# MLP down projection in pairs of feature blocks as a two by two block product with seven products

### Which function is being tuned?

```python
def first_block(x, c, ...):
    ...
        h2 = modulate(rms_norm(x, g_pre_mlp[l]), sh2, sc2)
        ff = jnp.square(jax.nn.relu(h2 @ w_mlp_in[l])) @ w_mlp_out[l]   # 1024 -> 4096 -> 1024
        x = x + gt2[:, None, :] * rms_norm(ff, g_post_mlp[l])
    return x
...
def conv_gated_ffn(h, w_up, ffn_dw, ffn_dw_b, w_down):   # second block, 1024 -> 2 x 2816 -> 1024
    u = jnp.einsum("bsd,df->bsf", h, w_up)
    u = dwconv_centred(u, ffn_dw, ffn_dw_b)
    gate, val = u[..., :D_FF_2], u[..., D_FF_2:]
    return jnp.einsum("bsf,fd->bsd", jax.nn.gelu(gate, approximate=True) * val, w_down)
```

### What was edited?

The down projection of the MLP is done for seven pairs (28 of the 32 blocks of 128 hidden features) with the seven products of the feed-forward stage, in the same SBUF buffers and by the same helpers; the last four blocks are done as before. Per pair there are two up blocks ("even" and "odd", 256 features each) and P1 to P7, in the order `MLP_STEPS`. ScalarE makes the high part of the up slabs instead of GpSimd. The buffers cover the memory operands `mt_hi`, `mt_lo` and a part of `mem_k`, which are stored to DRAM ahead of the pairs and loaded back after them. The hardware loops of ScalarE and VectorE over the quarters are gone. The diff, cut to its core:

```diff
-FF1_Q = 4
+FF1_J = 4 * D // (2 * P)
+FF1_PAIRS = FF1_J // 2 - 1
...
+MLP_STEPS = ("P1", "even", "P7", "P6", "P2", "P5", "P4", "P3", "odd")
+MLP_LAST_STEPS = ("P1", "even", "P7", "odd", "P6", "P2", "P5", "P4", "P3")
+MLP_TILES = 2 * len(MLP_STEPS)
+MLP_DOWN = 4 + MLP_TILES * FF1_PAIRS
...
+EVEN_BANKS, ODD_BANKS, PRODUCT_BANKS = (1, 0), (5, 4), ((2, 6), (3, 7))
...
+            def down_pair(u, h, w, k):
+                if follows(u):
+                    down_tile(u - 1, "P7" if h == 0 else "P3", 1).wait_full(sp)
                 for c in range(2):
-                    column_block(wi, q * 1024 + 512 * c, 2)
-                for s in range(2):
-                    for c in range(2):
-                        load(raw4, wo[:, 8 * q + 4 * s:8 * q + 4 * s + 4, 512 * c:512 * c + 512])
+                    sp.dma_start(dn_raw[:, 2 * h + c].rearrange("p (k n) -> p k n", k=2),
+                                 w[:, k:k + 2, 512 * c:512 * c + 512]).then_inc(dn_loaded[h], 16)
+
+            def mlp_up(j):
+                load(raw8, wi[:, :, 256 * j:256 * j + 256])
+
+            for j in range(3):
+                mlp_up(j)
+            for m in range(MT):
+                for h in range(2):
+                    Tile(turned("memnt", m, h)).wait_taken(sp)
+            for j, a in enumerate((mt_hi, mt_lo)):
+                sp.dma_start(kept_mt[:, j], a[:].bitcast(F32).rearrange("p k n -> p (k n)")).then_inc(memory_kept, 16)
+            for j in range(2):
+                Tile(memory_tile(j)).wait_taken(sp)
+            sp.dma_start(kept_k, mem_k[:, 0:4].rearrange("p k n -> p (k n)")).then_inc(memory_kept, 16)
+            sp.wait_ge(memory_kept, 16 * 3)
+            for h in range(2):
+                down_pair(0, h, wo, 2 * h)
+            for i in range(FF1_PAIRS):
+                for j in (2 * i + 3, 2 * i + 4):
+                    if j < FF1_J:
+                        mlp_up(j)
+                if i + 1 < FF1_PAIRS:
+                    for h in range(2):
+                        down_pair(i + 1, h, wo, 4 * (i + 1) + 2 * h)
+            for c in range(2):
+                load(raw4, wo[:, 4 * FF1_PAIRS:4 * FF1_PAIRS + 4, 512 * c:512 * c + 512])
+            down_tile(FF1_PAIRS - 1, "P3", 1).wait_full(sp)
+            sp.wait_ge(mlp_joined, 2)
+            for j, a in enumerate((mt_hi, mt_lo)):
+                sp.dma_start(a[:].bitcast(F32).rearrange("p k n -> p (k n)"), kept_mt[:, j]).then_inc(mt_back, 16)
+            sp.dma_start(mem_k[:, 0:4].rearrange("p k n -> p (k n)"), kept_k).then_inc(k_back, 16)
...
+            SUMS = ((T1, T3, B11), (T3, B22, T3), (T2, B22, T1), (T4, B21, T2))
+
+            def weight_sum(u, k):
+                o, a, b = SUMS[k]
+                if k == 0:
+                    g.wait_ge(dn_loaded[0], 32 * (u + 1))
+                    if follows(u):
+                        down_tile(u - 1, "P5", 1).wait_full(g)
+                else:
+                    g.wait_ge(t_made, 4 * u + k)
+                if k == 1:
+                    g.wait_ge(dn_loaded[1], 32 * (u + 1))
+                g.tensor_tensor(dn_raw[:, o], dn_raw[:, a], dn_raw[:, b], ALU.subtract).then_inc(t_made, 1)
+
+            def split_up(j):
+                r = (S0["mlp"] + j) % RING
+                g.wait_ge(mlp_slab_hi, j - 1)
+                g.tensor_tensor(w_lo[:, r], w_raw[:, r], w_hi[:, r].bitcast(F32), ALU.subtract).then_inc(slab_split, 1)
+
+            for j in range(2):
+                split(S0["mlp"] + j)
+            for i in range(FF1_PAIRS):
+                weight_sum(i, 0)
+                split_down(i, B11)
+                split_up(2 * i + 2)
+                for k in (1, 2, 3):
+                    weight_sum(i, k)
+                split_down(i, T3)
+                if i == FF1_PAIRS - 1:
+                    split_up(2 * i + 3)
+                split_down(i, T2)
+                split_down(i, B21)
+                if i < FF1_PAIRS - 1:
+                    split_up(2 * i + 3)
+                for w in (T1, T4, B22):
+                    split_down(i, w)
...
-            def mlp_quarter(q):
-                t0 = T0["mlp"] + 16 * q
-                for c in range(2):
-                    if q == 0 and c == 0:
-                        features_by_halves(t0, "nt2")
+            LEFT, RIGHT = 0, 2 * P
+            ROWS_OF = {"P1": (hf_hi[:, 0], hf_lo[:, 0], LEFT), "P7": (hf_hi[:, 0], hf_lo[:, 0], RIGHT),
+                       "P2": (hf_hi[:, 1], hf_lo[:, 1], LEFT), "P4": (hf_hi[:, 1], hf_lo[:, 1], RIGHT),
+                       "P5": (s1_hi, s1_lo, 0), "P6": (s2_hi, s2_lo, 0), "P3": (s4_hi, s4_lo, 0)}
+
+            def product(u, name):
+                w = WEIGHT_OF[name]
+                pe.wait_ge(dn_split, len(DN_ORDER) * u + DN_ORDER.index(w) + 1)
+                wh, wl = (a.rearrange("p (k n) -> p k n", k=2) for a in (dn_hi(w), dn_lo[:, w]))
+                ah, al, c0 = ROWS_OF[name]
+                for m in range(2):
+                    t = down_tile(u, name, m)
+                    t.wait_free(pe)
+                    c = slice(c0 + m * P, c0 + m * P + P)
+                    for k in range(2):
+                        ins = mm3(t.ap[:], ah[:, k, c], al[:, k, c], wh[:, k], wl[:, k],
+                                  k == 0, k == 1)
+                    ins.then_inc(t.full, 1)
+
+            features_by_halves(T0["mlp"], "nt2", DC)
+            for i in range(FF1_PAIRS):
+                for step in MLP_STEPS if i < FF1_PAIRS - 1 else MLP_LAST_STEPS:
+                    if step in ("even", "odd"):
+                        narrow(mlp_tiles(2 * i + 2 + (step == "odd"))[0], ht_hi, ht_lo, True)
                     else:
-                        features(t0 + 4 * c, 2, ht_hi, ht_lo)
-                rows_of_1024(t0 + 8, lambda s: Tile(t0 + 4 * s + 3).wait_taken(pe), hq_hi, hq_lo,
-                             by_rows=q == FF1_Q - 1)
-
-            for q in range(FF1_Q):
-                mlp_quarter(q)
+                        if step in ("P1", "P6"):
+                            all_taken(mlp_tiles(2 * i + (step == "P6")))
+                        product(i, step)
+            all_taken(mlp_tiles(FF1_J - 2) + mlp_tiles(FF1_J - 1))
+            w = {}
+            for h, m in BY_ROWS:
+                if h not in w:
+                    w[h] = wv(slab(), 4)
+                tokens_tile(Tile(T0["mlp"] + MLP_DOWN + 4 * h + m), *w[h], 0, m, True, True, ht_hi, ht_lo)
+                if m == NT - 1:
+                    state["owed"] += 1
+            pe.wait_ge(mt_back, 16 * 2)
...
-            def relu_quarter(q, t0, i=None):
-                for m in range(DC + 1):
-                    if m < DC:
-                        t = Tile(t0 + m, i, 16)
-                        t.wait_full(act)
-                        act.wait_ge(part_f32, q * DC + DC + m - 1)
-                        st.done(act.activation(hr[:, m % 2], t.ap[:], ACT.Relu), hr_ready)
-                    if m:
-                        act.wait_ge(part_f32, q * DC + DC + m)
-                        st.done(act.copy(hq_hi[:, m - 1], Tile(t0 + m - 1, i, 16).ap[:]), part_hi)
-
-            with st.loop(FF1_Q - 1, {"part_hi": DC, "hr_ready": DC}) as i:
-                relu_quarter(i, T0["mlp"], i)
-            relu_quarter(FF1_Q - 1, T0["mlp"] + 16 * (FF1_Q - 1))
-            last = T0["mlp"] + 16 * (FF1_Q - 1) + 8
-            post_and_norm(1, last, "nt3", ht_hi, 0)
+            left, right = slice(0, 2 * P), slice(2 * P, T)
+
+            def cast_down(u, w):
+                if w == B11:
+                    act.wait_ge(dn_loaded[0], 32 * (u + 1))
+                    if follows(u):
+                        down_tile(u - 1, "P5", 1).wait_full(act)
+                else:
+                    act.wait_ge(t_made, 4 * u + {T1: 1, T3: 2, T2: 3, B21: 3, T4: 4, B22: 4}[w])
+                if w in (T1, T4):
+                    down_tile(u, "P1" if w == T1 else "P7", 1).wait_full(act)
+                st.done(act.copy(dn_hi(w), dn_raw[:, w]), dn_cast)
+
+            def mlp_slab(j):
+                n = S0["mlp"] + j
+                act.wait_ge(slab_loaded[n % RING], 16 * (n // RING + 1))
+                st.done(act.copy(w_hi[:, n % RING], w_raw[:, n % RING]), mlp_slab_hi)
+
+            def mlp_relu(j):
+                for c in range(2):
+                    t = Tile(mlp_tiles(j)[c])
+                    t.wait_full(act)
+                    if j:
+                        act.wait_ge(squared, 2 * (j - 1) + c + 1)
+                    st.done(act.activation(hr[:, c], t.ap[:], ACT.Relu), hr_ready)
+
+            def mlp_even(j):
+                tiles = [Tile(t) for t in mlp_tiles(j)]
+                if j:
+                    down_tile(j // 2 - 1, "P5", 1).wait_full(act)
+                for c in range(2):
+                    act.wait_ge(squared, 2 * j + c + 1)
+                    st.done(act.copy(a21[:, c], tiles[c].ap[:, right]), mlp_hi)
+                    st.done(act.copy(hf_hi[:, 0, c, left], tiles[c].ap[:, left]), mlp_hi)
```

(258 more changed lines are left out.)

46 lines of the change are left out of this document (20 added, 26 removed).

### What does the profiler show before the change?

The page is one execution under the profiler, slowest core; times in us unless marked ns, Lnnn a source line. Parts: engine busy times, 40 slices in busy tenths (PEclk is TensorE's granted clock), DMA queues, the critical chain, the costliest instruction groups (busy, mean ns, idle before and its releaser), DMA issues.

```text
span 1500.9 us, 18350 instructions
## 1 busy us (share of the span) xinstructions
PE 1459.0 (97%) x7071; PEld 1185.4 (79%) x7071; DVE 735.1 (49%) x1117; ACT 454.7 (30%) x928; POOL 922.9 (61%) x365
## 2 busy tenths in 40 slices
PE   3999999999999999999999999999999999999998
PEld 3888877778888888888898754689779888888886
DVE  6997156563741111212262877532416555455655
ACT  3101134342520110102142466543414423333214
POOL 1857553445755656656567997266244989788653
PEclk9999999999999999999999999999999999999999
DMA  9875221232323232232243200133023323232121
GB/s 351 298 275 190 97 84 58 83 113 84 113 99 112 84 106 91 96 101 86 84 148 113 84 29 1 56 106 120 28 85 125 128 85 113 85 112 85 57 91 78
DMA packets 94099, 162.59 MB, mean 108 GB/s; under 512 B 3597, under 2 KB 44481, under 8 KB 94017
## 3 DMA queue, kind: packets, MB, share of 16 engines
q1 hardware_dynamic: 90896, 155.20, 30.4%
q10 hardware_dynamic: 3121, 6.26, 1.3%
HBM read 159.35 MB, written 2.10 MB: 108 GB/s over the span
## 4 chain that ended last, share of the span: by engine, by line
PE 85%; DVE 9%; ACT 3%; DMA 2%; issue 1%; POOL 1%; DVEq 0%; SPq 0%; ACTq 0%; POOLq 0%
PE bank L819 26%; PE bank L821 25%; PE bank L820 25%; DVE bank L1903 2%; DMA ada_w<-in_w_ada 1%; DVE smx L2269 1%; DVE x L1899 1%; PE bank L1255 1%; PE bank L1312 1%; PE bank L1331 1%; DVE bank L1899 1%; PE bank L1091 1%; DVE m L1899 1%; ACT junk L1442 1%; PE bank L1103 1%
## 5 line engine op out<-in xcount | busy, mean ns | idle before, releaser
L692 POOL TENSOR_TENSOR w_lo<-w_raw,w_hi 128x2048 fp32r<-128x2048 f32 x111 | 517.4, 4662 | 9.2
L690 POOL TENSOR_SCALAR w_hi<-w_raw 128x2048 fp32r<-128x2048 f32 x111 | 215.9, 1945 | 469.6 <-DMA w_raw<-in_w_in 112.2
L819 PE MATMUL bank<-ht_hi,w_hi 128*128 128x512 f32 (+1 forms) x1200 | 442.8, 369 | 0.4 <-DVE ht_lo L1899 0.3
L821 PE MATMUL bank<-ht_lo,w_hi 128*128 128x512 f32 (+1 forms) x1200 | 440.1, 367 | 0.0
L820 PE MATMUL bank<-ht_hi,w_lo 128*128 128x512 f32 (+1 forms) x1200 | 440.0, 367 | 0.0
L819 PEld LDWEIGHTS bank<-ht_hi,w_hi 128*128 128x128 f32 x1200 | 226.5, 189 | 41.3 <-issue 2.7
L821 PEld LDWEIGHTS bank<-ht_lo,w_hi 128*128 128x128 f32 x1200 | 226.4, 189 | 37.0
L820 PEld LDWEIGHTS bank<-ht_hi,w_lo 128*128 128x128 f32 x1200 | 226.6, 189 | 36.8 <-issue 0.5
L1903 DVE SCALAR_TENSOR_TENSOR uc<-bank,par,uc 128x511 f32<-128x511 f32 x88 | 66.0, 750 | 128.1 <-ACT uc L1841 125.3
L1899 DVE TENSOR_TENSOR facc<-bank,facc 128x512 f32<-128x512 f32 x64 | 44.3, 692 | 115.0 <-PE bank L821 111.4
L821 PE MATMUL bank<-w_lo,hq_hi 128*128 128x512 f32 x256 | 99.6, 389 | 0.0
(11 more groups left out here) (299 smaller groups left out, 2222.1 us busy)
## 6 DMA issues: line engine op xcount, KB each, us to landing
w_raw<-in_w_in SPq DMA_DIRECT2D x27, 1024.0 KB, 5.1
ada_w<-in_w_ada SPq DMA_DIRECT2D x48, 512.0 KB, 7.1
w_raw<-in_w_up SPq DMA_DIRECT2D x22, 1024.0 KB, 4.9
w_raw<-in_w_mlp_in SPq DMA_DIRECT2D x16, 1024.0 KB, 5.4
w_raw<-in_w_mlp_out SPq DMA_DIRECT2D x16, 1024.0 KB, 5.0
w_raw<-in_w_out SPq DMA_DIRECT2D x8, 1024.0 KB, 5.0
w_raw<-in_w_mem_kv SPq DMA_DIRECT2D x8, 1024.0 KB, 5.2
dn_raw<-in_w_down SPq DMA_DIRECT2D x16, 512.0 KB, 4.8
```

What stands on the lines that cost most here:

```text
L690: g.tensor_scalar(w_hi[:, r], w_raw[:, r], 1.0, 1.0, ALU.mult, ALU.mult).then_inc(slab_hi, 1)
L692: g.tensor_tensor(w_lo[:, r], w_raw[:, r], w_hi[:, r].bitcast(F32), ALU.subtract).then_inc(slab_split, 1)
L819: inc_free(pe.matmul(o, ah, bh, start=start, stop=False))
L821: return pe.matmul(o, ah, bl, start=False, stop=stop)
```

### What were the times without the change?

| | before |
|---|---|
| time, median of three | 1503.41 us |
| span of the profiled execution | 1500.9 us |
| PE busy | 1459.0 us (97%) |
| POOL busy | 922.9 us (61%) |
| DVE busy | 735.1 us (49%) |
| ACT busy | 454.7 us (30%) |
| chain that ended last: PE, DVE, ACT | 85%, 9%, 3% |
| first and last down matmul of the MLP on `hq_hi` start at | 449.6, 753.6 us |

### What was expected?

TensorE sets the pace before; after, each pair is bound by TensorE's idle time, GpSimd's serial work, then P5, P4, P3 and the odd block. 1503.4 + 70 (six pairs) + 10 (last pair) = 1583 us, range 1562 to 1606.

### Faster or slower?

The edit cost 6.3% of the run time.

| | before | after |
|---|---|---|
| time, median of four | 1504.53 us | 1599.16 us (1596.51 to 1601.08) |
| ratio to before | | 1.0628, 95% interval 1.0610 to 1.0646 |
| span of the profiled execution | 1500.9 us | 1599.3 us |
| first up matmul of the MLP to the first transpose behind its last down tile | 403.14 to 754.29, 351.15 us | 406.77 to 853.31, 446.54 us |
| TensorE in that stretch waits for GpSimd / for VectorE | 0 / 0.9 us | 82.3 / 11.3 us |

The change makes the kernel 94.6 us slower. The MLP stage alone is 95.4 us longer, so the difference lies within it. The two profiled executions lie 98.4 us apart; the other 3 us arise ahead of the stage, which starts 3.6 us later, and were not traced. It starts between 403.4 and 406.8 us in the five kernels that hold the change, so this part is not put down to the change.

What follows compares the result with a forecast made beforehand.

Steps and rivals of the forecast that it cites:

- TensorE sets the pace and 84 matmuls are saved: MLP pairs: TensorE, if never kept waiting, takes 40.7 us a pair against 43.5; seven pairs give back 19 us.
- TensorE idle ahead of P1: From the odd up block's end until B11 is cast and split, TensorE is idle about 10 us per pair.
- GpSimd's serial work of 26 us: Before P5: GpSimd's slab splits, weight sums, T3, T2, B21 and T1 run serially, 26.0 us; TensorE's own 23.7 is shorter.
- A period from P1 to P1 of 55 us: Each pair: 10 + 26 + 8.2 + 10.9 = 55 us against 43.5; six such pairs add 70 us.
- The last pair: Last of seven pairs, odd block ahead of P6: takes about 53 us, 10 more.
- Memory operands to DRAM and back: Saving and refetching the memory operands hides under the first up blocks and last down tiles, for 0 to 5 us.
- the sum's end: Close of the sum, 1503.4 + 70 + 10 = 1583 us: no wait was added behind the last pair.
- The strongest way to the other side: Odd block's chain is hidden behind misplaced work, TensorE stays busy, all 84 matmuls saved: 1484 us; faster had chance 0.05.

### Why was the prediction right, and what it left out?

The forecast was 1583 us in a range of 1562 to 1606, and 1599.2 were measured. The main cause: in the changed kernel ScalarE casts B11 and the next even up slab only after all of its work on the odd up block. TensorE fills that block directly before P1, so it stands idle for 10.2 us in each of seven pairs, and GpSimd, which needs both casts, starts 26 us of serial work that late. With these two casts moved ahead of the odd block's ReLU and nothing else changed the kernel took 1513.2 us, 9.6 more than the kernel before beside it (1503.6): 85 of the 94.6 us. The steps of the prediction, one by one:

- TensorE sets the pace and 84 matmuls are saved, a pair taking 40.7 us if TensorE never waits: close. With these two casts and that of the odd slab moved ahead, the pairs behind the first ran without waits in 41.1 us each.
- TensorE idle ahead of P1 for about 10 us per pair, summed from the durations of instructions in the kernel before: 10.2 us in each of the seven pairs.
- GpSimd's serial work of 26 us between the split of B11 and P5, which the forecast counted as the pace of that stretch: 608.6 to 634.4 us in one pair, 25.8 us.
- A period from P1 to P1 of 55 us against 43.5: four of six took 55.1 to 55.2 us, two took 56.8. Six together came to 334.1 us, 72.9 more than before, forecast 70. In the two longer ones the stretch of P5, P4 and P3 also ran in part at the lower clock (granted 0.84 from 686 to 697 us, where the other pairs show 1.00), on the path, for about 1.6 us each. The forecast had no term for the clock.
- The last pair, with its odd block ahead of P6, 10 us longer than one before: up to the point where P3 could have started it is 10.1 us longer.
- Memory operands to DRAM and back for 0 to 5 us: none in the changed kernel. GpSimd did wait 15 us for the first down weights, to 426.2, but B11's cast came only at 438. With the casts moved ahead 1.9 us show in front of the first P1.
- What failed is the sum's end. It took the last pair to run on into the last down tiles without a wait. TensorE waited 10.4 us there, once, for the bank of P5: VectorE joins three pairs of running sums (10.8 us) and makes four low parts (3.1 us) before it adds P5 and so frees the bank, and TensorE came back at the lower clock for another 1.9 us (108 matmuls in 26.4 us, for 24.5). With the three casts moved ahead and all joins put behind P3 this wait was gone, and the kernel took 1494.3 us for 1506.6 with the casts alone.

The sum: the forecast was 79.6 us over the kernel before; the misses are 10.4 at the last P3, 2.9 in the six periods and 1.9 behind the last P3, which gives 94.8 against 94.6 measured. The measured time lies in the range given, 16 us above the forecast of 1583.

The strongest way to the other side that the prediction named, 1484 us with TensorE never waiting, would have needed another order of the queues. With the two casts and the odd slab's cast moved ahead and the joins put behind P3 the kernel takes 1494.3 us, 9.3 us faster than before, of the 19 that the matmuls are worth. Of the other 10 us, 5.4 are waits of the first pair (2.0 ahead of P1, 1.3 ahead of the even block, 2.1 ahead of P5) and 1.0 the later wait for VectorE. Behind the first wait ahead of P5 TensorE was at the lower clock (12 matmuls in 4.4 us for 2.9 in the pair after it), another 1.6, and the five periods that follow took 41.1 us for 40.8, about 1.3 in all. The rest, under 1 us, was not traced.

The Trainium skill (GPSIMD Engine Reference, section 3.1) gives 4497 ns for a two-input float32 operation of 2048 elements on GpSimd; here the split of a slab took 4.6 to 4.7 us. An estimate by that figure makes the two slab splits of the serial part 0.2 us shorter together, which changes nothing in the account.

### What carries over to other kernels?

When a stage is rebuilt with the helpers of another, write down for each engine what stands directly ahead of each operand that the critical engine needs next: an operand whose data are already there is late if its cast is queued behind work on a block that is just being made. Moving one of two late casts gained 5 us (a single run) and moving both gained 85, because the wait only went on to the next operand of the same queue. Busy time did not show it: GpSimd was busy for 35 us of a pair both when TensorE waited for it (55.1 us a pair) and when it kept up (42.4 us).

### What did the runs show of the hardware?

VectorE's additions with both inputs in SBUF slowed down beside GpSimd. Of six in a row, 128x512, while GpSimd cast and split the last slabs, three took 1.5, 2.3 and 4.9 us, and the six 10.8 us together; they took 0.69 us each while GpSimd was idle, in the same execution and in the kernel with the joins moved; additions of a PSUM bank and an SBUF operand took 0.69 us beside GpSimd too. The Trainium skill (SBUF — State Buffer, section "Who interferes with whom") says that a VectorE instruction with two SBUF inputs contends with a GpSimd instruction that reads SBUF, that the shared ports are an exclusive lock, and that the order of issue decides which of the two blocks. The trace agrees: each of the three long additions began while a GpSimd instruction ran and ended 0.5 to 0.6 us behind its end (the longest, 4.89 us, at 820.6 us, where the split beside it ended at 820.05), and the other three of the six began with GpSimd idle.

After each idle stretch of 10.2 us TensorE ran at first at the lower of its two clock levels, 1.2 for 2.4 GHz: the granted clock was 0.50 or 0.51 in the first 3 us behind each of the seven. The kernel after from the start of P1 of the second pair:

```profile
core 0: us, PE busy (x) PEld busy (x) DVE busy (x) ACT busy (x) POOL busy (x), PEclk, DMA share, GB/s
...
498.60:504.00 5.40, 5.40 (x15) 4.25 (x16) 0.97 (x2) 0.00 (x0) 5.40 (x2) 0.58 0.63 191
```

Matmuls followed each other at 0.43 us at first, instead of 0.23. In the whole stage TensorE was busy 353.4 us. Before it was 350.7, and 19 are saved, so about 22 us of its busy time is, by this estimate, the clock. Hardly any of it cost time, since P1 runs while GpSimd is at its 26 us of serial work in any case; what did cost is the clock behind waits that end on the path, some 5 us. The Trainium skill (TensorE: Matmul & The Clock Gate, section "What's actually happening") describes the throttled clock as the default that activity releases, which agrees with these rows. A waiting engine's busy time is therefore no measure of its work.
